# Expert outputs added into token sums by indirect transfers, with the last norm on loaded sums

### What is the reference?

```python
# sparse attention: for every query the top n_sel admissible keys by score, then softmax over those
_, idx = lax.top_k(score, n_sel)
...
xp = layer_norm(DN_ALPHA * xp + mix_p, ln1_g[l], ln1_b[l])
...
def hier_moe(x, ...):            # 16 experts, every token goes to two
    ...
    for e in range(N_EXPERTS):
        g, u = jnp.split(x @ w_gate_up[e], 2, axis=-1)
        y = y + gate[:, e:e + 1] * ((jax.nn.silu(g) * u) @ w_down[e])
    return y
...
tokens = layer_norm(DN_ALPHA * tokens + ffn, ln2_g[l], ln2_b[l])
```

### What does the change do?

Expert outputs are no longer stored by expert and gathered by token. A DRAM tensor of sums by token is begun with the rows of x1; after each expert's evictions, now multiplied by the row's gate over alpha, GpSimd issues two indirect transfers that add 96 rows each to the tensor (unused slots go to spare rows). The rows of x1 carry eight more columns (token number, the two experts, the two gates), so each is 4128 bytes; VectorE forms from them, for each expert, the rows' target and gate. After the last add, the sums are loaded in four transfers and normalised; since the sums are of x1 plus outputs over alpha, the norm's epsilon is divided by alpha squared. ScalarE no longer multiplies x1 by alpha, and its sum of a tile stands ahead of the squares of the tile before. The y_by_expert tensor is gone, and x1 of tiles six to eight is loaded later into the residual buffer (before: seven and eight), as the buffer's end moves.

Three other parts: in the threshold search the next candidate is formed from the last one in one operation, so each bit has one dependent small operation less; TensorE turns the first sample's keys, into other PSUM banks, ahead of the last pair of prompt values; the reciprocal of a sample's row sums moves from behind its exponential to the next round of VectorE's loop.

The diff, cut to its core:

```diff
+    DP = D + 8
+    C_TOKEN, C_EXPERT, C_GATE = D, (D + 1, D + 3), (D + 2, D + 4)
+    YACC = sb("y", [128, TT, DP], XLo)
...
+    YSUM = nc.dram_tensor("x1_and_experts_by_token", (1 + TOK + MR, D), f32, kind="Internal").ap()
+    FILLS = [YSUM[1 + TOK:, :].rearrange("p (a b) -> p a b", b=256)]
+    flat = XS[0:E * MS, :].rearrange("r d -> (r d)").rearrange("(p a b) -> p a b", p=MR, b=256)
+    n = flat.shape[1]
+    FILLS += [flat[:, n * i // 8:n * (i + 1) // 8, :] for i in range(8)]
...
-        first_max(lm, G1[:, 6, :], G16[:, 1, :, :], G1[:, 7, :], G16[:, 2, :, :], PRIO[:, 0:16], 16)
+        first_max(lm, G1[:, 6, :], G16[:, 1, :, :], column(C_EXPERT[0]), G16[:, 2, :, :], PRIO[:, 0:16], 16)
         link(v.scalar_tensor_tensor(lm, G16[:, 2, :, :], -3.0 * BIG, lm, ALU.mult, ALU.add))
-        first_max(lm, G1[:, 8, :], G16[:, 3, :, :], G1[:, 7, :], G16[:, 4, :, :], PRIO[:, 0:16], 16)
+        first_max(lm, G1[:, 8, :], G16[:, 3, :, :], column(C_EXPERT[1]), G16[:, 4, :, :], PRIO[:, 0:16], 16)
...
-        link(v.tensor_scalar(G1[:, 9, :], G1[:, 5, :], 1.0, None, ALU.add))
+        link(v.tensor_scalar(G1[:, 9, :], G1[:, 5, :], 1.0, ALPHA, ALU.add, ALU.mult))
         link(v.reciprocal(G1[:, 9, :], G1[:, 9, :]))
-        link(v.tensor_tensor(G1[:, 9, :], G1[:, 9, :], G1[:, 3, :], ALU.mult))
-        link(v.tensor_tensor(G1[:, 10, :], G1[:, 9, :], G1[:, 5, :], ALU.mult))
+        link(v.tensor_tensor(column(C_GATE[0]), G1[:, 9, :], G1[:, 3, :], ALU.mult))
+        link(v.tensor_tensor(column(C_GATE[1]), column(C_GATE[0]), G1[:, 5, :], ALU.mult))
...
+            def begin_sums(t):
+                sp.wait_ge(s_x1, t + 1)
+                sp.dma_start(YSUM[1 + 128 * t:1 + 128 * t + 128, :], YACC[:, t, 0:D]).then_inc(s_sums_begun, 16)
+
+            for t in range(TT - 3):
+                begin_sums(t)
             sp.wait_ge(s_w_out_products, TT * NWC)
             for e in range(2):
                 sp.dma_start(WG[e][:, :, :], WG_D[e]).then_inc(s_gate_up_loaded[e], 16)
                 sp.dma_start(WD[e][:, :, :], WD_D[e]).then_inc(s_down_loaded[e], 16)
+                if e == 0:
+                    for t in range(TT - 3, TT):
+                        begin_sums(t)
...
                 if not isinstance(e, int) or e + 3 < E:
                     sp.wait_ge(s_expert_rows_turned, 4 * e + 8)
+                    sp.wait_ge(s_row_columns, 2 * e + 4)
                     sp.dma_start(XG[:, 1 - par, :, :], of(XS_1, e + 3)).then_inc(s_expert_rows_loaded[1 - par], 16)
-                if not isinstance(e, int) or e > 0:
-                    sp.wait_ge(s_expert_out, 4 * e)
-                    sp.dma_start(of(YS_1, e - 1), YE[:, 1 - par, :, :]).then_inc(s_expert_out_kept[1 - par], 16)
...
+            for i, (t0, n) in enumerate(YT_LOADS):
+                sp.dma_start(YT[:, t0:t0 + n, :], YSUM[1 + 128 * t0:1 + 128 * (t0 + n), :].rearrange("(t p) d -> p t d", p=128)
+                             ).then_inc(s_sums_loaded[i], 16)
             for t in range(TT):
                 sp.wait_ge(s_y_ready, t + 1)
                 sp.dma_start(O["y_prompt"][128 * t:128 * t + 128, :] if t < TP else O["y_sample"],
-                             YACC[:, t, :]).then_inc(s_y_stored, 16)
+                             YACC[:, t, 0:D]).then_inc(s_y_stored, 16)
...
-            for i in range(2):
-                pool.wait_ge(s_expert_out_kept[i], 16 * (E // 2))
-
-            def gather(ys):
-
-                for i in range(TT + 2):
-                    if i < TT:
-                        wait(pool, s_comb, i - 3)
-                        for c in range(2):
-                            g.indirect_dma_start(YG[:, i % 4, c, :], None, ys,
-                                                 bass.IndirectOffsetOnAxis(SLOT[:, c, i:i + 1], 0)).then_inc(s_rows_gathered[i % 4], 16)
-                    if i >= 2:
-                        t = i - 2
-                        pool.wait_ge(s_alpha, TT + t + 1)
-                        g.tensor_tensor(YACC[:, t, :], YACC[:, t, :], YG[:, t % 4, 0, :], ALU.add).then_inc(s_first, 1)
-
-            n_max = pool.value_load(NMAX[0:1, 0:1], min_val=0, max_val=TOK)
-            with pool.If(n_max <= MS):
-                gather(YS[0:E * MS, :])
-            with pool.If(n_max > MS):
-                pool.wait_ge(s_ost, 16 * E * (MT_MAX - 1))
-                gather(YS)
...
+            def add_rows(par, h, done):
+
+                g.indirect_dma_start(YSUM, bass.IndirectOffsetOnAxis(ROWT[:, par, h:h + 1], 0), YE[:, par, h, :], None,
+                                     compute_op=ALU.add).then_inc(done, 16)
+
+            pool.wait_ge(s_sums_begun, 16 * TT)
+            for e in range(E):
+                wait(pool, s_expert_out_kept[1 - e % 2], 32 * ((e + 1) // 2))
+                for h in range(2):
+                    pool.wait_ge(s_expert_out, 4 * e + 2 * h + 2)
+                    add_rows(e % 2, h, s_expert_out_kept[e % 2])
...
+            def turn_keys(b_):
+
+                pe.wait_ge(s_keys_loaded[b_ % 2], 16 * (b_ // 2 + 1))
+                for hp in range(4):
+                    if b_ >= 2:
+                        pe.wait_ge(s_keys_T_stored[(1, 1, 0, 0)[hp]], (2 * b_, 2 * b_ - 1, 2 * b_, 2 * b_ + 1)[hp])
+                    elif b_ == 1 and hp == 3:
+                        pe.wait_ge(s_keys_T_stored[0], 3)
+                    for j in range(4):
+                        last = tr(PS[:, key_bank(b_, hp), 128 * j:128 * j + 128],
+                                  KC[:, b_ % 2, j, 128 * hp:128 * hp + 128], IDENT)
+                    last.then_inc(s_keys_turned, 1)
+
             for j in range(NPAIR + 2):
+                if j == NPAIR + 1:
+                    pe.wait_ge(s_max_done, 2 * NPAIR)
+                    turn_keys(0)
...
-            for par in range(2):
-                expert_silu(0, par)
-                if par == 0:
-                    act.wait_ge(s_scat, 16 * 2 * TT)
-                for t in range(5 * par, TT if par else 5):
-                    a_(YACC[:, t, :], YACC[:, t, :], ACT.Copy, scale=ALPHA).then_inc(s_alpha, 1)
+            expert_silu(0, 0)
+            expert_silu(0, 1)
...
+            link(a_(ST[:, 0, 53:54], MISC[:, 286:287], ACT.Sqrt))
+            for i in range(TT + 1):
+                out = lambda t: PS[:, 2 * (t % 2):2 * (t % 2) + 2, :].rearrange("p a b -> p (a b)")
                 if i < TT:
-                    act.wait_ge(s_rows_gathered[i % 4], 32 * (i // 4 + 1))
-                    a_(YG[:, i % 4, 0, :], YG[:, i % 4, 0, :], ACT.Copy, scale=G1[:, 9, i:i + 1]).then_inc(s_alpha, 1)
-                if i >= 3:
-                    t = i - 3
-                    act.wait_ge(s_comb, t + 1)
-                    out = PS[:, 2 * (t % 2):2 * (t % 2) + 2, :].rearrange("p a b -> p (a b)")
-                    link(a_(out, YACC[:, t, :], ACT.Copy, accum_out=ST[:, t, 0:1]))
-                    link(a_(ST[:, t, 1:2], ST[:, t, 0:1], ACT.Copy, scale=-1.0 / D))
-                    link(a_(out, YACC[:, t, :], ACT.Square, bias=ST[:, t, 1:2], accum_out=ST[:, t, 2:3]))
-                    a_(ST[:, t, 50:51], ST[:, t, 2:3], ACT.Sqrt, scale=1.0 / D, bias=MISC[:, 284:285]).then_inc(s_std_ready, 1)
+                    load = [j for j, (t0, n) in enumerate(YT_LOADS) if t0 <= i < t0 + n][0]
+                    act.wait_ge(s_sums_loaded[load], 16)
+                    sum_step = mark(a_(out(i), YT[:, i, :], ACT.Copy, accum_out=ST[:, i, 0:1]))
+                if i >= 1:
+                    act.wait_ge(s_mean_ready, i)
+                    square_step = mark(a_(out(i - 1), YT[:, i - 1, :], ACT.Square, bias=ST[:, i - 1, 1:2],
+                                          accum_out=ST[:, i - 1, 2:3]))
+                if i < TT:
+                    act.wait_ge(s_act_own, sum_step)
+                    a_(ST[:, i, 1:2], ST[:, i, 0:1], ACT.Copy, scale=-1.0 / D).then_inc(s_mean_ready, 1)
+                if i >= 1:
+                    act.wait_ge(s_act_own, square_step)
+                    a_(ST[:, i - 1, 50:51], ST[:, i - 1, 2:3], ACT.Sqrt, scale=1.0 / D, bias=MISC[:, 286:287]).then_inc(s_std_ready, 1)
...
+            link(v.tensor_scalar(CAND[:, :], THR[:, :], 1 << 30, None, ALU.bitwise_xor))
             for bit in range(30, -1, -1):
-                link(v.tensor_scalar(CAND[:, :], THR[:, :], 1 << bit, None, ALU.bitwise_xor))
                 count()
-                link(v.tensor_scalar(KEEP[:, :], CNT[:, :], float(NSEL_P), float(1 << bit), ALU.is_ge, ALU.mult))
-                link(v.tensor_tensor(THR[:, :], THR[:, :], KEEP[:, :], ALU.bitwise_xor))
+                link(v.tensor_scalar(KEEP[:, :], CNT[:, :], float(NSEL_P), float(1 << bit), ALU.is_lt, ALU.mult))
+                if bit > 0:
+                    link(v.scalar_tensor_tensor(CAND[:, :], KEEP[:, :], 1 << (bit - 1), CAND[:, :], ALU.bitwise_xor,
+                                                ALU.bitwise_xor))
+            link(v.tensor_tensor(THR[:, :], CAND[:, :], KEEP[:, :], ALU.bitwise_xor))
...
```

(141 more changed lines are left out.)

59 lines of the change are left out of this document (26 added, 33 removed).

### What did one profiled run look like?

How to read it: one execution, slowest core, us unless ns; L and a number is a source line. 1 busy time by engine, 2 the same in 40 slices (tenths; PEclk the granted TensorE clock), 3 DMA queues, 4 the chain that set the end, 5 groups by cost and what they waited for, 6 DMA issues and landing times.

```text
span 1689.0 us, 24897 instructions
## 1 busy us (share of the span) xinstructions
PE 1500.0 (89%) x10014; PEld 1348.4 (80%) x10014; DVE 887.4 (53%) x1579; ACT 552.8 (33%) x977; POOL 437.9 (26%) x460
## 2 busy tenths in 40 slices
PE   5989999999999999899999998999992599999910
PEld 5976579999998576689898997999992589898800
DVE  4025818999998676422455555443272033333327
ACT  3234542211111565511565655011020242222235
POOL 1734525723332000013343342322102100000055
PEclk8999999999999799999999998999996699999965
DMA  5110010223223901843111111345015678788355
GB/s 187 36 30 29 26 44 23 85 84 101 85 80 102 279 26 67 276 150 86 42 37 35 51 41 41 98 166 157 1 52 221 212 271 276 275 268 291 131 161 194
DMA packets 137799, 203.40 MB, mean 120 GB/s; under 512 B 14868, under 2 KB 89108, under 8 KB 137696
## 3 DMA queue, kind: packets, MB, share of 16 engines
q1 hardware_dynamic: 132512, 183.09, 33.7%
q0 software_dynamic: 5184, 18.88, 3.3%
HBM read 148.61 MB, written 53.33 MB: 120 GB/s over the span
## 4 chain that ended last, share of the span: by engine, by line
PE 84%; POOL 5%; DVE 5%; DMA 3%; issue 2%; ACT 1%; POOLq 0%; SPq 0%; DVEq 0%; ACTq 0%
PE psum L526 19%; PE psum L527 18%; PE psum L528 18%; PE psum L1291 10%; PE psum L1118 3%; PE psum L1108 2%; PE psum L1140 2%; PE psum L987 2%; PE psum L1089 2%; PE psum L1283 1%; POOL gathered_expert_out L922 1%; POOL y L927 1%; POOL x_by_expert L910 1%; PE psum L1243 1%; DMA x_in<-in_x_prompt 1%
## 5 line engine op out<-in xcount | busy, mean ns | idle before, releaser
L526 PE MATMUL psum<-x_hi,ring_hi 128*128 128x384 f32 x768 | 259.0, 337 | 0.5 <-ACT v L1477 0.5
L527 PE MATMUL psum<-x_hi,ring_lo 128*128 128x384 f32 x768 | 256.5, 334 | 0.0
L528 PE MATMUL psum<-x_lo,ring_hi 128*128 128x384 f32 x768 | 256.5, 334 | 0.0
L880 POOL CAST ring_hi<-ring_raw 128x512 fp32r<-128x512 f32 x88 | 66.9, 760 | 591.0 <-PE psum L528 422.2
L526 PE MATMUL psum<-w_hi,x_hi 128*128 128x256 f32 x576 | 175.0, 304 | 6.3 <-DVE channel_vectors L1739 3.7
L1291 PE MATMUL psum<-expert_rows_T,w_gate_up 128*128 128x192 f32 x1024 | 172.3, 330 | 0.7 <-ACT expert_rows_T L1659 0.7
L1291 PEld LDWEIGHTS psum<-expert_rows_T,w_gate_up 128*128 128x128 f32 x1024 | 170.1, 193 | 2.7 <-issue 0.9
L527 PE MATMUL psum<-w_hi,x_lo 128*128 128x256 f32 x576 | 166.3, 289 | 0.0
L528 PE MATMUL psum<-w_lo,x_hi 128*128 128x256 f32 x576 | 166.0, 288 | 0.0
L526 PEld LDWEIGHTS psum<-x_hi,ring_hi 128*128 128x128 f32 x768 | 144.2, 188 | 1.7 <-ACT v L1477 0.7
L527 PEld LDWEIGHTS psum<-x_hi,ring_lo 128*128 128x128 f32 x768 | 144.2, 188 | 1.1
(11 more groups left out here) (325 smaller groups left out, 3101.8 us busy)
## 6 DMA issues: line engine op xcount, KB each, us to landing
w_gate_up<-in_w_gate_up SPq DMA_DIRECT2D x16, 2048.0 KB, 9.9
ring_raw<-in_w_in SPq DMA_DIRECT2D x64, 256.0 KB, 3.4
w_down<-in_w_down SPq DMA_DIRECT2D x16, 1024.0 KB, 5.2
x_by_expert<-zeros SPq DMA_DIRECT2D x32, 384.0 KB, 5.1
expert_rows<-x_by_expert SPq DMA_DIRECT2D x16, 768.0 KB, 5.4
y_by_expert<-expert_out SPq DMA_DIRECT2D x16, 768.0 KB, 5.0
gate_sigmoid<-sigmoid_out SPq DMA_DIRECT2D x15, 576.0 KB, 3.2
w_raw<-in_w_in SPq DMA_DIRECT2D x16, 512.0 KB, 4.3
```

What stands on the lines that cost most here:

```text
L526: nc.tensor.matmul(out, ah, bh, start=first, stop=False)
L527: nc.tensor.matmul(out, al, bh, start=False, stop=False)
L528: return nc.tensor.matmul(out, ah, bl, start=False, stop=last)
L880: link(g.tensor_copy(RHI[:, p_ % 2, :, :], RRAW[:, p_ % 2, :, :]))
```

### How fast was the old version?

| | |
|---|---|
| time, median of 3 runs | 1684.24 us (1683.91 to 1687.85) |
| profiled execution | 1690.85 us, its span 1689.0 us |
| TensorE (PE) busy | 1500.0 us, 89% |
| VectorE (DVE) busy | 887.4 us, 53% |
| ScalarE (ACT) busy | 552.8 us, 33% |
| GpSimd (POOL) busy | 437.9 us, 26% |
| DMA | 203.40 MB, mean 120 GB/s |
| chain that ended last | PE 84%, POOL 5%, DVE 5%, DMA 3%, issue 2%, ACT 1% |

### Did it help?

New time over old: 0.9873, so faster.

| | before | changed |
|---|---|---|
| median | 1686.05 us (4 runs, 1683.91 to 1691.24) | 1665.65 us (4 runs, 1661.35 to 1668.82) |
| ratio | | 0.9873, 95% interval 0.9838 to 0.9908 |
| profiled execution | 1690.85 us, span 1689.0 us | 1661.35 us, span 1659.5 us |
| TensorE / VectorE / ScalarE / GpSimd busy | 1500.0 / 887.4 / 552.8 / 437.9 us | 1496.0 / 876.7 / 531.9 / 434.4 us |

The change makes the kernel 1.3% faster, 20.4 us by the medians.

The account below looks back on a forecast made before the run. TensorE bounds the experts, mostly GpSimd and VectorE the tail. Tail about 30 us less, early keys perhaps 1 less, scatter 4 and routing 1 more: minus 26, less waiting adds minus 24, so 1660 us, 1650 to 1674 for 8 in 10.

Parts of the forecast that it names:

- the main term: Tail behind the last expert eviction: replacing store, gather, adds and norm ends the span at 1658 instead of 1689 us.
- the sum of minus 24: Whole kernel: all terms gave minus 26 us, less a few for adds that wait in the tail.
- The tail: Last eviction to the end, 77 us before: about 30 us less, with ScalarE setting the new pace.
- From the last eviction's end to the first sum on ScalarE: Start of the new tail: eviction ends at 1611.9 us, last add lands by 1620, first load of sums by 1624.
- ScalarE's tile: Norm in the new tail: sum 1.0, squares 1.1 and small steps about 0.9 us, 3.1 us by nine tiles.
- The last step of the forecast's sum: End of the new tail: from 1652 us, VectorE's last step 1.5 us and the last store 3 us, given as 1658.
- The experts: The sixteen experts: TensorE busy 281.88 of 285 us; the sum held no term for a change there.
- the way to a slower kernel: Experts: slow adding transfers hold up the next evictions, 2 us an expert, plus 9 in the scatter, about 1695; slower 0.05.
- Sample attention: Around the sample attention: early first keys fill part of the 10 us that TensorE idles, perhaps 1 us.
- Threshold search: One operation less for each bit, but TensorE is busy 226.93 of 230 us there, so nothing gained.
- Scatter of longer rows: Scatter of tokens: DMA is the limit, and rows of 4128 bytes may cut worse, 0 to 9 us, say 4.
- Routing: Routing and the added columns: 1 us more.

### Why was the prediction right?

**Main cause.** The change is faster because the tail from the last expert eviction to the end fell from 77.8 us to 41.5 us, 36 us less. Before, GpSimd issued two gathers and made an add of 2.3 to 2.7 us for each of nine tiles, 5.8 to 6.6 us a tile while VectorE ran beside it; from 1665 us on VectorE needed another 21 us for the last tiles. Afterwards nothing of the gathers and adds stands behind the last expert: the last adding transfers, one load, then 2.6 us a tile. That GpSimd paced the old tail is shown by the kernel before with only that add moved to VectorE: its tail fell to 68.6 us and its time to 1674.9 us (some of these 9 us are two VectorE passes that no longer ran beside GpSimd's adds, 3.35 and 3.25 us instead of 1.2 to 1.3). That the order of ScalarE's steps was not the gain is shown by putting it back: 1666.1 us against 1665.7 us, with a tail of 42.5 us. Of the 36 us, 17 were lost again among the experts in the profiled execution; another 5 to 7 us were won in the sample attention. That is about 25 us, and the medians differ by 20.4: the changed kernel's profiled execution was its fastest, 4 us under its median, and no trace shows where its other runs lost those.

**The time, forecast 1660 us, range 1650 to 1674; measured 1665.65 us.** The direction, the range and the main term held, but that the sum of minus 24 came so near to the measured minus 20 was luck: 17 us were lost among the experts, where the forecast had nothing, and the tail (5 us), the sample attention (4 to 6 us) and the scatter of tokens (4 us) came out better than forecast by nearly as much.

**The tail, forecast 31 us less; measured 36 us less.** That the gathers and GpSimd's adds would be gone was right; what would pace the new tail was not. The forecast named ScalarE, but the chain runs on VectorE's two passes, 2.59 us a tile (1651.17 to 1653.76 us). From the last eviction's end to the first sum on ScalarE the forecast gave 12 us; it took 10.2 us (1618.75 to 1628.95 us). ScalarE's tile was put at 3.1 us, as the sum of all its rows (they give 3.0); it takes 2.50 us (sums start at 1636.85 and 1639.35 us), since the read of an accumulator, 0.19 us at 1637.80, overlaps the pass that follows it at 1637.89, and with the sum of the next tile between them no step waits for its own result. The last step of the forecast's sum does not add up either: 1652 and 1.5 and 3 are 1656.5, not 1658.

**The experts, forecast nothing; measured 17 us more in the profiled execution.** This is the step that failed: the forecast gave the wait for the adding transfers no cost in the queue that also loads the weights. The forecast named an adding transfer that takes too long as the way to a slower kernel, but looked for it at the next evictions, which never waited. It struck elsewhere: SyncE issued its loads in the order of the program, and the changed kernel put the wait for the next expert's row columns, which VectorE forms behind its steps on the hidden products and only when the earlier adds have landed, ahead of the weight loads. The weights were issued 4.3 us behind the hidden products instead of 0.1 us, and together with two other loads; they landed after 14.1 us instead of 9.9, and TensorE waited 11.8 us for them in 7 waits. Behind the longest of these, 3.8 us from 1352 us on, the granted clock was 0.50 from 1356 to 1360 us, the lower of its two levels (1.2 GHz), and back at 1.00 from 1362 us; by the granted clocks of these stretches that cost about 3.4 us more (an estimate). With the weights issued first the kernel took 1646.4 us, the experts 317.3 us, as before, and TensorE waited for no weights. With the order kept and the adds turned into plain writes (the sums then leave out x1 and the other expert) it took 1648.3 us in one run, the experts 321.8 us, and TensorE waited 2.8 us. So the loss is the queue order and the cost of the adds together: 18.4 us from one expert's hidden products to the weights' landing, where the experts come every 17.3 us before. Either alone stays within (17.0 us with plain writes, 12.2 us with weights first). Of the 4.3 us that the issue was late, the adds' own landing is little: with plain writes it was still 3.7 us late.

The adding transfers are dear for the DMA engines: from 1330 to 1600 us 11.01 MB of them held the engines for 21.7% of the time in the changed kernel, where as plain writes 11.80 MB held them for 11.5%, half as long a MB. With the weights issued first, 11.80 MB of adds held them for 28.4%. The page "DMA: Bandwidth & Descriptors" of the Trainium skill, in "Rules for kernel authors", says that an accumulating DMA reads its destination and writes it later, with nothing holding the bytes in between, so that one waits for the earlier DMA's semaphore. The trace fits an extra read by the longer hold alone (1.97% against 0.97% a MB); its count of bytes read from HBM is 143.99 MB with adds and with plain writes alike. No run here left the wait out.

**Sample attention, forecast 1 us less; measured 5 to 7.** The forecast counted only the early turning of the first keys. But each of its rounds was a chain through VectorE, which stood in a reciprocal's wait for the exponential while the next keys waited to be copied. With both parts applied alone to the kernel before, a round fell from 5.75 to 5.28 us and the time by 7 us (ratio 0.9959, 0.9944 to 0.9973). By the traces, from the last product of the prompt's values to the last turned sample output it took 56.3 us in the kernel before and 54.8 us in two others with the old sample attention, and 49.6 to 50.6 us in the five with the new one. How much of it is the reciprocals and how much the keys was not tried.

**Threshold search, forecast nothing: right.** Alone on the kernel before it gives 0.9997 (0.9987 to 1.0007). VectorE's busy time from 480 to 540 us fell from 57.97 to 45.43 us, and TensorE was busy for all 60 us with and without it.

**Scatter of longer rows, forecast 4 us more; measured nothing** (27.3 and 27.4 us, 2592 packets in both). The forecast took the DMA engines for the limit there; the chain of the kernel before goes through GpSimd's 18 issues, one every 1.26 us, and only the last landing, 5.65 us, stands behind them, though the DMA engines were close to full too (90% busy from 1294 to 1321 us). Routing: 0.3 us more from the last turned tokens (1273.6 and 1263.2 us) to the first issue (1293.5 and 1283.4 us), where 1 us was forecast.

**What stays of the 10 us ahead of the scatter.** Between these two profiles the sample attention is 6.6 us. Another 3.3 us are the clock: in the one profile of before TensorE had a longer stretch at 1.2 GHz at the start of prompt attention (granted clock 0.59 from 560 to 570 us; six of the seven other profiles have 1.00 there, and that with the weights issued first, which comes there 3 us later, has 0.86), and the stage's products with the values took from 549.3 to 677.4 us, 128.1 us, where all seven others took 124.8, whether the search was changed or not. That is no effect of the change. What little is left was not traced.

### What carries over to other kernels?

A tail behind the last product can be worth more than its engines' busy shares say: move its work under the products, where another engine is idle, and count its pace by the engine whose steps of one tile add up to most, for each engine in turn. When a wait is added to a queue that also issues prefetches, compute for each prefetch the time from free buffer to landing against the period of the loop, and issue what the bottleneck needs first ahead of what waits. Here a transfer that adds held the DMA engines about twice as long as a plain one and landed later (7.0 us against 5.3 in the median, in the same queue order); it was free only as long as that margin held.

### What did the runs show that was not expected?

- An adding indirect transfer of 96 rows takes GpSimd 1.41 us to issue, a writing one 0.90 us, and holds the DMA engines twice as long a MB in the same queue order (21.7% of 270 us for 11.01 MB against 11.5% for 11.80 MB).
- A DVE pass with two SBUF operands was stretched by a GpSimd add beside it: the last pass of the norm took 1503 ns in the mean before, and 1284 ns when the add was gone from GpSimd; one, at 1670.03 us beside an add from 1669.77 us on, took 3.25 us. The page "SBUF — State Buffer" of the Trainium skill, in "Who interferes with whom", says that such an instruction contends with a GpSimd instruction that reads SBUF, and these two means agree.
- The changed kernel's four runs spread over 7.5 us (1661.35 to 1668.82), and with the weights issued first over 2.6 us. That is no sign that waits just over their margin make times unsteady: 18 runs of the kernel before, whose TensorE never waits for weights, spread over 7.0 us (1683.46 to 1690.47).
